# Turning the gated rows of the experts on VectorE instead of TensorE

## The edit

VectorE transposes the gated rows itself, in blocks of 32 by 32, straight into the tile from which the down products are made. So that a block-wise transpose gives the right order, column group j of the up products no longer takes a quarter of neighbouring columns: it takes the columns 32j to 32j+31 of every 128, so the moving operand is read in runs of 32 elements, 128 apart. The turn on TensorE, its semaphore and ScalarE's copy are gone. TensorE's order is now up(i+1), down(i), so the down products and VectorE's add come one step earlier. The loads of the weights are as before.

```diff
@@ tensor: up, turn
+                        blocks = RING[:, slot, k % 4, :, 0:4 * w].rearrange("p a (b j q) -> p a b j q", j=4, q=32)
                         for j in range(4):
-                            mm = pe.matmul(PS[32 * j:32 * j + 32, i % 2, 0:2 * w].rearrange("p (a n) -> p a n", a=2), X[:, k, UNIT * u:UNIT * (u + 1)],
-                                           RING[:, slot, k % 4, :, w * j:w * (j + 1)], start=(k == 0), stop=(k == KT - 1))
+                            mm = pe.matmul(PS[32 * j:32 * j + 32, i % 2, 0:2 * w].rearrange("p (a b q) -> p a b q", a=2, q=32), X[:, k, UNIT * u:UNIT * (u + 1)],
+                                           blocks[:, :, :, j, :], start=(k == 0), stop=(k == KT - 1))
                     mm.then_inc(up_done, 1)
-
-                def turn(e, i):
-                    pe.wait_ge(hid_done, at(e, i + 1))
-                    ge(pe, ht_done, at(e, i))
-                    for j in range(4):
-                        mm = pe.matmul(PS[32 * j:32 * j + 32, 2, 0:P], HID[:, i % 2, 32 * j:32 * j + 32], ident[:], start=True, stop=True)
-                    mm.then_inc(turned, 1)
...
                     if i + 1 < N:
                         static_up(i + 1)
-                    turn(None, i)
-                    if i:
-                        down(None, i - 1, STEPS[i - 1])
+                    down(None, i, STEPS[i])
                     extras(i)
-                down(None, N - 1, STEPS[N - 1])
@@ scalar
-                def turned_out(e, i, step):
...
-                    turned_out(None, i, STEPS[i])
@@ vector: product
                     dve.wait_ge(silu_done, at(e, i + 1))
-                    ge(dve, turned, at(e, i - 1))
-                    if w == P:
-                        last = dve.tensor_tensor(HID[:, i % 2, :], SIL[:, i % 2, :], PS[:, i % 2, w:2 * w], ALU.mult)
-                    else:
...
-                    last.then_inc(hid_done, 1)
+                    dve.tensor_tensor(HID[:, i % 2, 0:w], SIL[:, i % 2, 0:w], PS[:, i % 2, w:2 * w], ALU.mult).then_inc(hid_done, 1)
+                    dve.wait_ge(hid_done, at(e, i + 1))
+                    ge(dve, down_done, at(e, i - 1))
+                    dve.transpose(HT[:, i % 2, 0:w], HID[:, i % 2, 0:w]).then_inc(ht_done, 1)
...
                         product(None, i + 1, STEPS[i + 1])
-                    if i:
-                        static_add(i - 1)
+                    static_add(i)
                     extras(i)
-                static_add(N - 1)
```

More of the change, by code:

```diff
@@ L2421, in moe_phase @@
         late_in = [sem(f"moe_late_in{i}") for i in range(LR)]
-        (order_set, up_done, silu_done, hid_done, turned, ht_done, down_done, y_done, sl_set, gathered, xe_out, items_set, chain_sem) = (
-            sem("moe_" + n) for n in ("order_set", "up_done", "silu_done", "hid_done", "turned", "ht_done", "down_done", "y_done",
+        (order_set, up_done, silu_done, hid_done, ht_done, down_done, y_done, sl_set, gathered, xe_out, items_set, chain_sem) = (
+            sem("moe_" + n) for n in ("order_set", "up_done", "silu_done", "hid_done", "ht_done", "down_done", "y_done",
                                       "sl_set", "gathered", "xe_out", "items_set", "chain"))
@@ L2761, in _ @@
                             up(e, i + 1, LATE_STEPS[i + 1], XA)
-                        turn(e, i)
-                        if i:
-                            down(e, i - 1, LATE_STEPS[i - 1])
-                    down(e, PER - 1, LATE_STEPS[PER - 1])
+                        down(e, i, LATE_STEPS[i])
                     gather_late(e + 2)
@@ L2851, in _ @@
                             silu(e, i + 1, LATE_STEPS[i + 1])
-                        turned_out(e, i, LATE_STEPS[i])
                     gathered_late(e + 2)
@@ L3015, in _ @@
                             product(e, i + 1, LATE_STEPS[i + 1])
[L3016 to L3022, removed]
+                        u = LATE_STEPS[i][4]
+                        if i == 0:
+                            dve.wait_ge(rows_written[NG - 2], 64 * len(GROUPS[NG - 2]))
+                            dve.wait_ge(late_written, e * 64 + 64)
+                        add(e, i, LATE_STEPS[i], 0, begun.get(u))
+                        begun[u] = i
                         if i == 4:
@@ L3025, in _ @@
                             one_hot(0, EXTRA, POSX[:, :, bass.ds(e + 1, 1)]).then_inc(late_sl, 1)
-                    add(e, PER - 1, LATE_STEPS[PER - 1], 0, begun[LATE_STEPS[PER - 1][4]])
                 dve.wait_ge(g2_out, 4)
```

## The computation

```python
D_MODEL = 1024; D_FF = 2816; N_EXPERTS = 8; TOP_K = 2

def swiglu(x, w1, w3, w2):
    return jnp.dot(jax.nn.silu(jnp.dot(x, w1)) * jnp.dot(x, w3), w2)

def moe_swiglu(h, router_w, w1, w3, w2):
    ...
    y = lax.map(lambda a: swiglu(a[0], w1[a[1]], w3[a[1]], w2[a[1]]),
                (x_slots.reshape(n_blocks, MOE_BLOCK, shape[-1]), block_e))
    out = jax.ops.segment_sum(y.reshape(cap, shape[-1]).astype(F32) * slot_gate[:, None], slot_tok,
                              num_segments=n + 1)[:n]
```

## Where the time went without the edit

| | before |
|---|---|
| median of three runs | 2218.67 us (2206.73 to 2226.88) |
| the profiled execution | 2211.11 us |
| its span | 2209.6 us |
| TensorE busy | 1965.7 us, 89% |
| VectorE busy | 579.8 us, 26% |
| ScalarE busy | 398.7 us, 18% |
| read from HBM | 523.22 MB |

### Profiler output for the unedited kernel

The page is one execution under the profiler, slowest core; times in us unless marked ns, Lnnn a source line. Parts: engine busy times, 40 slices in busy tenths (PEclk is TensorE's granted clock), DMA queues, the critical chain, the costliest instruction groups (busy, mean ns, idle before and its releaser), DMA issues. The chain is left out here.

```text
span 2209.6 us, 55198 instructions
## 1 busy us (share of the span) xinstructions
PE 1965.7 (89%) x24331; PEld 1357.2 (61%) x24331; DVE 579.8 (26%) x1485; ACT 398.7 (18%) x1105; POOL 72.6 (3%) x131
## 2 busy tenths in 40 slices
PE   6898788687789999899897699999999999999975
PEld 3566566566467777656566676666766656666533
DVE  2002655554310000132156434111121111111103
ACT  2001543333110000101223212111111111010102
POOL 0000011010000000000000000000000000000001
PEclk9999999999899999999998669999999999999987
DMA  7973799999524140394412037699999888879894
GB/s 263 337 265 102 201 365 400 298 350 342 199 108 153 57 168 23 97 304 160 121 39 72 13 103 294 248 384 341 371 375 376 331 326 321 339 265 410 312 407 167
DMA packets 261146, 541.54 MB, mean 245 GB/s; under 512 B 27445, under 2 KB 70386, under 8 KB 260908
## 3 DMA queue, kind: packets, MB, share of 16 engines
q1 hardware_dynamic: 246086, 490.20, 62.0%
q0 software_dynamic: 13088, 45.49, 5.7%
q10 hardware_dynamic: 1734, 2.32, 0.4%
HBM read 523.22 MB, written 14.75 MB: 243 GB/s over the span
## 5 line engine op out<-in xcount | busy, mean ns | idle before, releaser
L2619 PE MATMUL PS<-moe_ring,moe_X 128*32 128x256 f32 (+1 forms) x5760 | 316.6, 367 | 24.7 <-DMA moe_ring<-in_moe_w 18.4
L2619 PEld LDWEIGHTS PS<-moe_ring,moe_X 128*32 128x32 f32 x5760 | 191.7, 111 | 134.0 <-issue 23.8
L2639 PE MATMUL PS<-moe_ring,moe_HT 128*32 128x256 f32 x4224 | 264.6, 380 | 2.9 <-DVE moe_Y L2892 1.7
L1079 PE MATMUL PS<-H,ffn_ring 128*128 128x320 f32 x704 | 191.5, 435 | 3.5 <-ACT H L238 3.5
L2619 PE MATMUL PS<-moe_ring,H 128*32 128x256 f32 (+1 forms) x3456 | 187.0, 364 | 8.1 <-issue 4.5
L2639 PEld LDWEIGHTS PS<-moe_ring,moe_HT 128*32 128x32 f32 x4224 | 144.9, 110 | 67.2 <-issue 5.7
L1079 PEld LDWEIGHTS PS<-H,ffn_ring 128*128 128x128 f32 x704 | 134.8, 192 | 60.0 <-issue 4.7
L2774 ACT ACTIVATE moe_silu<-PS 128x128 f32<-128x128 f32 (+1 forms) x144 | 38.6, 268 | 667.9 <-PE PS L2619 667.9
L2619 PEld LDWEIGHTS PS<-moe_ring,H 128*32 128x32 f32 x3456 | 115.4, 111 | 69.0 <-issue 7.4
L422 PE MATMUL PS<-H,w_ring 128*128 128x320 f32 x512 | 147.5, 447 | 11.0 <-DMA w_ring<-in_w_in_even 5.8
L780 PE MATMUL PS<-ident,KV 128*128 128x128 f32 x832 | 117.2, 296 | 42.5 <-DMA KV<-in_cache_win_kv 29.9
(11 more groups left out here) (493 smaller groups left out, 1991.0 us busy)
## 6 DMA issues: line engine op xcount, KB each, us to landing
moe_ring<-in_moe_w SPq DMA_DIRECT2D x168, 1024.0 KB, 9.9
moe_ring<-in_moe_w SPq DMA_DIRECT2D x40, 2048.0 KB, 15.0
ada_ring<-in_ada_w SPq DMA_DIRECT2D x24, 2048.0 KB, 13.5
KV<-in_cache_win_kv SPq DMA_DIRECT2D x80, 512.0 KB, 16.6
KV<-in_cache_moba_kv SPq DMA_DIRECT2D x64, 512.0 KB, 14.6
KV<-in_cache_moba_kv POOLq DMA_DIRECT2D x64, 512.0 KB, 10.6
ffn_ring<-in_ffn_w SPq DMA_DIRECT2D x14, 2048.0 KB, 12.8
moe_ring<-in_moe_w SPq DMA_DIRECT2D x32, 512.0 KB, 6.9
```

Of the source, the lines that this page charges most:

```text
L1079: mm = pe.matmul(PS[:, 2 * (f % 2) + w, 0:TOK], RING[:, (n + w) % R, k, m * P:(m + 1) * P], rhs[:, k, :], start=(k == 0), stop=(k == KT - 1))
L2619: mm = pe.matmul(PS[32 * j:32 * j + 32, i % 2, 0:2 * w].rearrange("p (a n) -> p a n", a=2), X[:, k, UNIT * u:UNIT * (u + 1)], RING[:, slot ...
L2639: mm = pe.matmul(PS[32 * g:32 * g + 32, 3, 0:256], HT[:, i % 2, 32 * j:32 * j + 32], rows[:, 256 * g:256 * (g + 1)], start=(j == 0), stop= ...
```

## Forecast, written ahead of the run

The prediction took TensorE, without a gap in the experts, as the bound: of 32 us of turns, 9 us, perhaps half of 16 us, and 3 to 5 us would remain, 20 to 22 us, giving 2198 us, range 2178 to 2216 us.

## Measured

New time over old: 0.9876, so faster.

| | before | after |
|---|---|---|
| median of four runs | 2216.15 us (2206.73 to 2226.88) | 2189.78 us (2186.80 to 2194.99) |
| ratio | | 0.9876, 95% interval 0.9849 to 0.9904 |
| span of the profiled execution | 2209.6 us | 2185.2 us |
| TensorE busy | 1965.7 us | 1930.1 us |
| VectorE busy | 579.8 us | 620.9 us |

The medians are 26.4 us apart; the interval of the ratio makes that 21 to 33 us.

A forecast was written before the change was run, and what follows sets the result against it.

The forecast's parts named there:

- the turn's 0.22 us: On TensorE between up and down products: removing it from all 144 steps takes off 144 x 0.22 = 32 us.
- VectorE's transpose: 128x128 f32, between product and down products: 0.3 to 0.6 us, its chain ending within the next up products, 3.46 us.
- runs of 32 elements in the moving operand: Weight reads of the up products, before in runs of 128: expected to cost nothing, as narrow steps read 64 already.
- A slowdown of these products by 10%: Rival: slower weight reads on 3.46 us in 144 steps, 50 us against 32 saved, 2237 us; slower by over 1%: 0.08.
- The sum: Part of the 32 us of turns expected to reach the kernel's end: 20 to 22 us, about 1%.
- the share taken off the two groups of six units: In these 72 steps, 16 us of turns: perhaps half kept, since weights come with the queues at 0.99.
- a panel's slot that comes free a step earlier: The down panel's slot, freed earlier, was to help the two six-unit groups keep perhaps half of 16 us.
- The seven-unit group: 42 steps with the queues at 0.82: should keep its 9 us.
- The last two groups: The last two experts, already waiting for weights (18.4 us before the up products): keep 3 to 5 us.
- even chances on both sides: Whole kernel: faster by over 1% 0.46, within 1% 0.46.

## Looking back

### Why the prediction was right, and where its sum was off

The main cause of the gain is the time that the turn held TensorE. The kernel went from 2216.15 to 2189.78 us; with four products of the turn's shape, whose result nobody reads, put back on TensorE, and all else of the change kept, it took 2213.73 us, against 2216.59 us of the kernel before in the same comparison. With the order of the products put back instead, and no turn, it stayed at 2187.67 us. So neither the earlier down products nor ScalarE's saved copy carries the gain.

Below, the first pair of profiles is the kernel before and the changed kernel with the old order (turn or no turn, both in the old order); the second is the changed kernel with the turn's time put back and the changed kernel itself (both in the new order).

- The prediction held that TensorE runs without a gap in the experts, and that each of the 144 steps would lose the turn's 0.22 us, 32 us in all. Right in the main, though TensorE's gaps made 34.6 of the experts' 790 us before: a wide step went from 5.40 to 5.18 us, and the two pairs differ by 34.2 and 29.2 us over the experts, or by 33.0 and 32.3 us once TensorE's gaps and the time lost to a lower granted clock are taken out. This is an estimate from the traces: the time lost is TensorE's busy time times the part of the granted clock that was missing.
- It held that VectorE's transpose would take 0.3 to 0.6 us and hide behind the next up products. Right: 0.31 us for 128x128 float32, and the rows lie ready 4 us before they are needed. The Trainium skill's page "VectorE: DVE Perf Modes", section "The three transpose paths", gives 311 ns for 128x128 in bf16 and says that only blocks of 32 by 32 are turned. This trace agrees on the time, with a median of 311 ns for float32. The strided columns of the up products make turned blocks enough.
- It held that runs of 32 elements in the moving operand cost nothing. Right: the up products of a wide step take 3.46 us before and after. A slowdown of these products by 10%, named as the strongest way to a slower kernel, did not come about.
- The sum was 20 to 22 us, and 26.4 us came. The step that failed is the share taken off the two groups of six units. The prediction took a DMA share of 0.99 at 361 GB/s as queues at their end, and let these groups keep only half of their 16 us, helped by a panel's slot that comes free a step earlier. They kept about all: 18.6 us in the first pair, where the order was the old one and no slot came free earlier, and 15.3 us in the second. The 361 GB/s were the rate of the first 50 us of these groups, and the loads were not at their end: in two later windows of 50 us they went from 387 and 383 GB/s before to 395 and 404 GB/s after. The kernel before had shown 408 GB/s between 2100 and 2150 us, so the room was there to be read.
- The seven-unit group was given its full 9 us and saved 9.2 us in the first pair and 15.0 us in the second. Its turns make 9.2 us. By the same estimate the 15.0 us are 8.8 us of TensorE's work, 2.8 us of gaps and 3.4 us of clock: with the turn's time put back, one wide step's up products took 6.44 us there, at a granted clock of 0.50 for most of them.
- The last two groups were given 3 to 5 us. Together they saved 6.5 us in the first pair and lost 1.0 us in the second. The two-unit expert at the end saved nothing (86.5 us in the kernel before, 86.8 us in the one after): there TensorE waits for weights, 18.4 us before and 21.6 us after, so that the saved turns became longer waits. With half of the bytes loaded this expert did get 3.6 us shorter.
- That the total came within 6 us is in part luck. In the profiled executions the experts alone gave 39.2 us, and the stages ahead of them, which the change doesn't touch, took 14 us longer after than before. The kernel ended 1.2% faster, just past the 1% at which the prediction had even chances on both sides.

The waits for weights in the last expert, from the waits of TensorE between the last two sends, before:

```profile
PE PS L2619 <- DMA moe_ring<-in_moe_w: 18.4, 7, 5.5
```

and after:

```profile
PE PS L2620 <- DMA moe_ring<-in_moe_w: 21.6, 9, 3.8
```

The profiled experts are 39.2 us shorter, where the turns make 32. By the same estimate, 33.0 us of it is TensorE's work at full clock and 6.3 us is the granted clock: its lower stretches cost 11.3 us before and 5.0 us after. TensorE's gaps sum to the same, 34.6 and 34.7 us: those for which the profile names no cause fell from 11.0 to 6.5 us, and the waits for weights rose from 22.0 to 26.9 us.

Two things stay open. Whether the change itself spares the clock is not shown: each kernel has one profile, and the kernel before with halved loads, which has the turn, lost only 1.7 us to it. And the kernel with the turn's time put back measured some 5 us under the kernel before, with an interval that includes none.

### What to carry to other kernels

Where one engine runs almost without a gap, price what an idle engine could do in its place by the busy engine's own time per step, here 0.22 us in 144 steps, and then see that the replacement ends before it is needed. The Trainium skill's page "VectorE: DVE Perf Modes", section "Rules for kernel authors", sends a 128x128 transpose to TensorE where a result in PSUM will do. Here the measurement went the other way: TensorE was the engine with no time left, and choosing the columns so that blocks of 32 by 32 are enough paid 26 us.

Before a gain is written off to loads, compare their rate with the highest that the same trace shows, and not only their share of the time. Here only the last expert, in which TensorE already waited 18.4 of 86.5 us for its loads, gave nothing in either pair of profiles. And before two profiles are compared by stage, look at the granted clock of each: here it made 6.3 of 39.2 us.

### What was not expected of the hardware

- A DMA share near 1 was not the end of the rate: in the kernel before, 361 GB/s went with a share of 0.99, 387 GB/s with 1.01 and 408 GB/s with 1.04, in windows of 50 us.
- The moving operand of a float32 product, read in runs of 32 elements 128 apart, came as fast as in runs of 128: 3.46 us for the up products of a wide step.
- The stages ahead of the experts, the same in all kernels, ended between 1386 and 1400 us in the profiled executions. Those 14 us are half the size of the whole gain.
